# The end of a dense layer by token tile, and the first projection chunk of the next layer by token tile

## The diff under test

In the dense layer the last group's up chunk now stands ahead of the down chunk before the last, and the last three halves (one of that down chunk, two of the last) are multiplied tile by tile. Their activations and the last half's rounded weights have buffers of their own. Tile 0's transposes for layer 1 stand in TensorE's list ahead of tile 1's last half. In layer 1 VectorE makes the remainders of the first two weight halves in new buffers between the residual's steps, the residual's steps go by tile, fourteen idle transposes go, and the first projection chunk is multiplied tile by tile.

```diff
+DENSE_CHUNKS[-3:-1] = [DENSE_CHUNKS[-2], DENSE_CHUNKS[-3]]
...
+        last_w = DENSE_GROUPS[-1][1]
+        a_hi_last, a_lo_last = (nc.alloc_sbuf_tensor_at(name, [P, NT, last_w], F32R, offset=xT_at + 4 * (KD * SEQ + n * NT * last_w))
+                                for n, name in enumerate(("a_hi_last", "a_lo_last")))
+        w_hi_last = rounded("w_hi_last", [P, last_w * D // (2 * P)], TMP0)
+
+        def rounded_half(q, last):
+            return w_hi_last if last else w_hi[q % SPLIT_BUFS]
+
+        in_lo_first = [nc.alloc_sbuf_tensor_at("in_lo_first0", [P, SLOT // 2], F32R, offset=xT_at),
+                       rounded("in_lo_first1", [P, SLOT // 2], PROJ0 + 2 * SLOT)]
...
+                    if L > 0 and j == 0:
+                        act_e.wait_ge(lo_ready, 2 * DENSE_IN_SLOT_3 + 2)
                     src, w = projection_half(L, j)
                     nc.scalar.copy(in_hi[j % 2][:, 0:w], src).then_inc(in_hi_ready, 1)
...
-                if L > 0:
-                    act_e.wait_ge(lo_ready, 2 * DENSE_IN_SLOT_3 + 2)
                 projection_rounded(0)
                 if L > 0:
                     projection_rounded(1)
-                    residual_squares(2 * L)
-                for t in range(NT):
+                for t in range(NT):
+                    if L > 0:
+                        residual_squares(2 * L, (t,))
                     for h in range(2):
                         bank_read(act_e, (L, "norm1", t, h))
...
+                        to = a_hi_last if T > 1 and u == len(widths) - 1 else a_hi
+                        nc.scalar.copy(to[:, t if T > 1 else u % 2, 0:w], ps[:, turn_bank(t), 0:w]).then_inc(a_hi_ready, 1)
...
+            def add_dense(t):
+
+                dve.wait_ge(dense_done, 1)
+                if t == NT - 1:
+                    dve.wait_ge(half_done, DENSE_HALVES)
+                for h in range(2):
+                    v = x[:, t, 512 * h:512 * h + 512]
+                    ins = V.tensor_tensor(v, v, ps[:, 4 + 2 * t + h, :], ALU.add)
+                ins.then_inc(x_dense, 1)
...
+                def weights_remainder(j):
+
+                    src, w = projection_half(L, j)
+                    dve.wait_ge(in_hi_ready, L * IN_HALVES + j + 1)
+                    to = in_lo_first[j] if L > 0 and j < 2 else in_lo[j % 2]
+                    V.tensor_tensor(to[:, 0:w], src, in_hi[j % 2][:, 0:w].bitcast(F32), ALU.subtract).then_inc(in_lo_ready, 1)
+
+                if L == 0:
+                    normed_turned(L, "norm1", 0)
+                    tokens_remainder(0, 0)
+                    normed_turned(L, "norm1", 1)
+                    tokens_remainder(1, 0)
+                else:
+                    weights_remainder(0)
+                    add_dense(0)
+                    weights_remainder(1)
+                    residual_scaled(2 * L, 0)
+                    normed_turned(L, "norm1", 0)
+                    tokens_remainder(0, 0)
+                    add_dense(1)
+                    tokens_remainder(0, 1)
+                    residual_scaled(2 * L, 1)
+                    normed_turned(L, "norm1", 1)
+                    tokens_remainder(1, 0)
+                    tokens_remainder(1, 1)
                 for j in range(IN_HALVES):
...
+                        if swapped and q == 2 * len(chunks) - 3:
+                            hidden(len(widths) - 1, q - 2)
...
-            for t in range(NT):
-                dve.wait_ge(dense_done, 1)
-                if t == NT - 1:
-                    dve.wait_ge(half_done, DENSE_HALVES)
-                for h in range(2):
-                    v = x[:, t, 512 * h:512 * h + 512]
-                    ins = V.tensor_tensor(v, v, ps[:, 4 + 2 * t + h, :], ALU.add)
-                ins.then_inc(x_dense, 1)
             mixers(1)
...
+            def project_first_by_tile(L):
+
+                rows = KD // 2
+                for t in range(NT):
+                    if t > 0:
+                        turned_norm(L, (t,))
+                    key = (L, "proj", 0, t)
+                    bank_taken_over(pe, key)
+                    b = ps[:, bank(key), :]
+                    for half in range(2):
+                        wh, wl = (v[half][:, :].rearrange("p (k w) -> p k w", k=rows) for v in (in_hi, in_lo_first))
+                        pe.wait_ge(in_hi_ready, L * IN_HALVES + half + 1)
+                        pe.wait_ge(n_lo_ready, 4 * L + 2 * t + half + 1)
+                        for k in range(rows):
+                            for n, part in enumerate((n_hi, n_lo)):
+                                mm(b, part[:, rows * half + k, P * t:P * t + P], wh[:, k, :],
+                                   start=(half == 0 and k == 0 and n == 0), stop=False)
+                        pe.wait_ge(in_lo_ready, L * IN_HALVES + half + 1)
+                        for k in range(rows):
+                            ins = mm(b, n_hi[:, rows * half + k, P * t:P * t + P], wl[:, k, :],
+                                     start=False, stop=(half == 1 and k == rows - 1))
+                        if half == 1:
+                            done(ins, key)
+                        elif t == NT - 1:
+                            ins.then_inc(in_used, 1)
...
-                if L > 0:
-                    keep_busy(14, 0)
-                turned_norm(L)
+                if L == 0:
+                    turned_norm(L)
+                else:
+                    project_first_by_tile(L)
                 for c in range(SPLIT_CHUNKS - 1):
-                    project_split(L, c)
...
-                        pe.wait_ge(a_lo_ready, n0 + (u + 1) * T)
+                        if not (T > 1 and m == len(chunks) - 1):
+                            pe.wait_ge(a_lo_ready, n0 + (u + 1) * T)
                         if u % span == 0 and y_free:
                             y_free(u // span)
-                    if T > 1 and m == len(chunks) - 1:
+                    if T > 1 and m == len(chunks) - 2:
+                        products(2 * m, kind, u, 0)
+                        turn_hidden(u + 1)
                         for t in tiles:
-                            for half in range(2):
-                                products(2 * m + half, kind, u, half, (t,))
-                        continue
+                            products(2 * m + 1, kind, u, 1, (t,))
+                            pe.wait_ge(a_lo_ready, n0 + (u + 2) * T)
+                            products(2 * m + 2, kind, u + 1, 0, (t,))
+                            if t == tiles[-1]:
+                                before_last_tile()
+                            products(2 * m + 3, kind, u + 1, 1, (t,))
+                        break
...
+                inputs_split=dense_inputs_split, before_last_tile=lambda: turned_norm(1, (0,)))
```

More of the change, by code:

```diff
@@ L916, in turned @@
                         w = widths[u]
-                        nc.scalar.copy(a_hi[:, t if T > 1 else u % 2, 0:w], ps[:, turn_bank(t), 0:w]).then_inc(a_hi_ready, 1)
+                        to = a_hi_last if T > 1 and u == len(widths) - 1 else a_hi
+                        nc.scalar.copy(to[:, t if T > 1 else u % 2, 0:w], ps[:, turn_bank(t), 0:w]).then_inc(a_hi_ready, 1)
                 for m, (kind, u) in enumerate(chunks):
@@ L939, in ffn_rounded_parts @@
                             turned(len(widths) - 1)
-                        nc.scalar.copy(w_hi[q % SPLIT_BUFS][:, 0:w], src[:, w * half:w * half + w]).then_inc(hi_ready, 1)
+                        to = rounded_half(q, T > 1 and q == 2 * len(chunks) - 1)
+                        nc.scalar.copy(to[:, 0:w], src[:, w * half:w * half + w]).then_inc(hi_ready, 1)
                         for step in extra.get(q, ()):
@@ L1158, in latent_heads @@
                 V.tensor_tensor(x2, r[:, 2], r[:, 3], ALU.add).then_inc(mla_ready, 1)
+            def add_dense(t):
[6 more added lines that the diff above has]
+                ins.then_inc(x_dense, 1)
             def mixers(L):
-                for t in range(NT):
-                    residual_scaled(2 * L, t)
                 if L == 0:
+                    for t in range(NT):
+                        residual_scaled(2 * L, t)
                     setup_gains()
@@ L1178, in mixers @@
                         turned_mixer_inputs(L, 0)
[L1179 to L1183, removed]
+                    if L == 0 or j > 1:
+                        weights_remainder(j)
+                    if (L, j) == (0, 0):
                         tokens_remainder(0, 1)
@@ L1430, in turned @@
                         dve.wait_ge(a_hi_ready, n + 1)
-                        V.tensor_tensor(a_lo[:, b, 0:w], ps[:, turn_bank(t), 0:w], a_hi[:, b, 0:w].bitcast(F32),
+                        last = T > 1 and u == len(widths) - 1
+                        hi, lo = (a_hi_last, a_lo_last) if last else (a_hi, a_lo)
+                        V.tensor_tensor(lo[:, b, 0:w], ps[:, turn_bank(t), 0:w], hi[:, b, 0:w].bitcast(F32),
                                         ALU.subtract).then_inc(a_lo_ready, 1)
```

(34 more changed lines are left out.)

## The computation

```python
def swiglu(h, w_gate, w_up, w_down):
    return (jax.nn.silu(h @ w_gate) * (h @ w_up)) @ w_down
...
    for layer in range(DEPTH):
        h = rmsnorm(x, mix_norm[layer])
        proj = h @ w_in[layer]
...
        x = x + merged @ w_out[layer]
        h = rmsnorm(x, ffn_norm[layer])
        if layer % 2 == 0:
            j = layer // 2
            x = x + swiglu(h, dense_w_gate[j], dense_w_up[j], dense_w_down[j])
```

## Baseline

| | |
|---|---|
| time, median of 3 | 1719.94 us (1719.81 to 1720.07) |
| profiled execution | 1720.95 us |
| span of its trace | 1719.2 us |
| TensorE busy | 1681.7 us, 98% |
| VectorE busy | 1267.4 us, 74% |
| ScalarE busy | 1003.7 us, 58% |
| mean granted TensorE clock | 0.993 |

### Its profile

One profiled execution on the slowest core, in us unless ns is written; L12 is line 12 of the kernel. 1 busy time (PEld: TensorE's weight loads), 2 busy tenths in 40 slices (PEclk: granted clock), 3 DMA queues, 4 the chain that ended last, 5 costly groups with the idle time before them and its releaser, 6 DMA issues.

```text
span 1719.2 us, 18912 instructions
## 1 busy us (share of the span) xinstructions
PE 1681.7 (98%) x7764; PEld 1306.0 (76%) x7764; DVE 1267.4 (74%) x1138; ACT 1003.7 (58%) x925; POOL 60.4 (4%) x88
## 2 busy tenths in 40 slices
PE   9999999999899999989999999999999999999998
PEld 7766557888787655678888888888888888888886
DVE  5655546444456544678998988988988989989887
ACT  4433435343334345357777777777777777777774
POOL 1100000000001100000000000000000000000002
PEclk9999999999999999989999999999999999999999
DMA  9454236453344622679999999999999999999992
GB/s 311 164 175 150 67 122 247 170 195 123 138 154 162 225 67 99 241 278 388 356 376 383 360 378 386 360 382 376 363 389 376 363 388 368 375 382 357 383 373 99
DMA packets 205779, 475.09 MB, mean 276 GB/s; under 512 B 7131, under 2 KB 21057, under 8 KB 205688
## 3 DMA queue, kind: packets, MB, share of 16 engines
q1 hardware_dynamic: 201908, 462.76, 74.3%
q0 software_dynamic: 2624, 9.44, 1.5%
q10 hardware_dynamic: 1156, 1.61, 0.3%
HBM read 468.01 MB, written 5.79 MB: 276 GB/s over the span
## 4 chain that ended last, share of the span: by engine, by line
PE 88%; DVE 6%; ACT 2%; issue 1%; DMA 1%; POOL 1%; DVEq 0%; ACTq 0%
PE ps L2095 59%; PE ps L1724 7%; PE ps L1752 5%; PE ps L2026 3%; PE ps L1759 3%; DVE w_lo L1463 2%; PE ps L2124 1%; PE ps L2046 1%; ACT w_hi L940 1%; PE ps L1859 1%; PE ps L1803 1%; PE ps L1845 1%; PE ps L1892 1%; PE ps L2053 1%; DMA arena<-in_dense_w_gate_dram 0%
## 5 line engine op out<-in xcount | busy, mean ns | idle before, releaser
L1463 DVE TENSOR_TENSOR w_lo<-arena,w_hi 128x2048 fp32r<-128x2048 f32 (+1 forms) x366 | 828.7, 2274 | 177.7 <-ACT w_hi L940 176.8
L940 ACT CAST w_hi<-arena 128x2048 fp32r<-128x2048 f32 (+1 forms) x366 | 694.1, 1897 | 224.5 <-PE ps L2095 224.5
L2095 PE MATMUL ps<-w_hi,e_hi 128*128 128x512 f32 x896 | 356.7, 398 | 0.0
L2095 PE MATMUL ps<-w_hi,e_lo 128*128 128x512 f32 x896 | 351.0, 392 | 0.0
L2095 PE MATMUL ps<-w_lo,e_hi 128*128 128x512 f32 x896 | 241.4, 391 | 0.0
L2095 PEld LDWEIGHTS ps<-w_lo,e_hi 128*128 128x128 f32 x896 | 168.4, 188 | 37.0
L2095 PEld LDWEIGHTS ps<-w_hi,e_lo 128*128 128x128 f32 x896 | 168.6, 188 | 35.1
L2095 PEld LDWEIGHTS ps<-w_hi,e_hi 128*128 128x128 f32 x896 | 168.5, 188 | 34.8
L2095 PE MATMUL ps<-w_hi,a_hi 128*128 128x512 f32 x532 | 167.8, 397 | 3.0 <-DVE a_lo L1431 3.0
L2095 PE MATMUL ps<-w_hi,a_lo 128*128 128x512 f32 x532 | 165.5, 392 | 0.0
L2095 PE MATMUL ps<-w_lo,a_hi 128*128 128x512 f32 x532 | 142.2, 392 | 0.0
(11 more groups left out here) (342 smaller groups left out, 1760.0 us busy)
## 6 DMA issues: line engine op xcount, KB each, us to landing
arena<-in_moe_w_gate_dram SPq DMA_DIRECT2D x56, 2048.0 KB, 10.6
arena<-in_moe_w_up_dram SPq DMA_DIRECT2D x56, 2048.0 KB, 10.7
arena<-in_moe_w_down_dram SPq DMA_DIRECT2D x56, 2048.0 KB, 9.9
arena<-in_w_in_dram SPq DMA_DIRECT2D x19, 2048.0 KB, 8.0
arena<-in_dense_w_gate_dram SPq DMA_DIRECT2D x5, 2048.0 KB, 7.9
arena<-in_dense_w_up_dram SPq DMA_DIRECT2D x5, 2048.0 KB, 8.9
arena<-in_dense_w_down_dram SPq DMA_DIRECT2D x5, 2048.0 KB, 7.7
arena<-in_nsa_cmp_w_dram SPq DMA_DIRECT2D x4, 2048.0 KB, 8.8
```

The costliest lines, as they stand in the source:

```text
L940: nc.scalar.copy(w_hi[q % SPLIT_BUFS][:, 0:w], src[:, w * half:w * half + w]).then_inc(hi_ready, 1)
L1463: V.tensor_tensor(w_lo[q % SPLIT_BUFS][:, 0:w], src[:, w * half:w * half + w], w_hi[q % SPLIT_BUFS][:, 0:w].bitcast(F32), ALU.subtract).th ...
L2095: ins = mm(out_, lhs, rhs, start=(opening and k == 0 and n == 0), stop=(closing and k == rows - 1 and n == len(which) - 1))
```

## Measured

Change in run time: +0.25%.

| | before | after |
|---|---|---|
| time, median of 17 runs | 1719.81 us (1717.92 to 1721.33) | 1723.44 us (1722.00 to 1725.26) |
| ratio to before | | 1.0025, 95% interval 1.0018 to 1.0031 |
| profiled execution | 1720.95 us | 1722.78 us |
| span of its trace | 1719.2 us | 1721.0 us |
| TensorE busy | 1681.7 us | 1677.7 us |

The changed kernel is slower by 3.6 us in the medians. Its span is only 1.8 us longer, because this execution reached the change 1.32 us sooner: the first product of the last gate chunk starts at 431.82 instead of 433.14. So both traces are read over one stretch, from that product to the first product of the second projection chunk. That is 53.80 us before (433.14 to 486.94) and 57.13 us after (431.82 to 488.95): +3.33 us. What lies behind the stretch is equal within 0.2 us (1719.2 - 486.94 = 1232.26, and 1721.0 - 488.95 = 1232.05).

The account below looks back on a forecast made before the run. A serial chain at the dense layer's end, not TensorE, was taken to bound the kernel there. Projection start +1.0, between the tiles +2.8 and clock -0.4 summed to +3.4 us: 1723.4 us, range 1720.6 to 1725.8.

Parts of the forecast that it names:

- the frame: End of the dense layer into layer 1: a serial chain behind the weights' load bounds the kernel; the change keeps it.
- The load and the dense half: Dense layer's end: 1.5 us of TensorE waits saved, last remainder about 1.5 us sooner, projection weights landing near 462.2.
- Tile 0's chain: Layer 1's start: weight remainders around tile 0's additions, then the scaling; tile 0's transposes near 470.8, 0.5 us later.
- The six last products and the projection's start: Behind tile 0's transposes: six products cost about 2.6 us at 1.2 GHz, projection starts near 475.0, +1.0 us.
- The gap between the tiles: Layer 1's first projection chunk: tile 1's transposes, gains, rounding and remainder lie between the tiles' products, +2.8 us.
- The clock: TensorE at layer 1's projection: clock low until about 477.8, falling on two products fewer, -0.4 us.
- The strongest way to no loss: Clock back as soon as TensorE resumes: 3.2 us off transposes and products, ending at 1720.1 us; no chance of its own.

Follow-up runs that it names:

- the first four experiments: Changed kernel with layer 1 put back: 1717.20 us; residual's steps first: 1714.95; tile 0's addition before the first weight remainder: 1722.71; wait filled with 76 idle transposes: 1721.34.
- the last two experiments: Changed kernel with layer 1's first projection chunk multiplied for both tiles half by half: 1728.35 us; with tile 0's transposes behind tile 1's last six products: 1725.11 us.

## Review

### Why the prediction held in its sum, and where its steps missed

The forecast was 1723.4 us and the time is 1723.44 us.

Below, "the stretch" runs from the first product of the dense layer's last gate chunk to the first product of layer 1's second projection chunk: 53.80 us before, 57.13 us after.

**The main cause.** In the changed kernel tile 0's residual still waits for layer 1's first weights, so that going by tile does not let layer 1 start any sooner, and what the new order adds behind the weights' landing is lost in full. With the dense layer's half of the change alone the kernel took 1717.20 us, ratio 0.9982 (0.9972 to 0.9991), and the stretch 50.57 us. So the reordered dense chunks are a gain of 3.2 us over the stretch, and layer 1's half takes back 6.6: 2.86 us because the first projection product starts later, 2.85 us of waiting between tile 0's and tile 1's products, and 0.85 us more because the clock is low for longer in the chunk's products. Most of the later start comes from VectorE's list. Tile 0's addition stands behind the first weight remainder, and ScalarE idled 1.75 us for it; the second remainder then held up GpSimd, whose operation on the sum of squares took 0.98 us instead of 0.19.

Two lists bind tile 0 to the weights' load. ScalarE squares it only behind the rounding of both weight halves, as in the kernel before, and VectorE adds it behind the first weight remainder, which is new. With only the addition moved ahead of that remainder TensorE's wait for tile 0 fell from 9.75 to 8.56 us and the kernel took 1722.71 us, since ScalarE's order stayed. With the residual's steps put ahead of the weights' in both lists, and the rest of the change kept, that wait vanished (4.6 us of shorter ones are left), the stretch took 48.00 us and the kernel 1714.95 us, ratio 0.9967 (0.9955 to 0.9980) to before. What ScalarE's order is worth alone was not measured. The forecast had the frame right: it said that the change keeps the chain behind the landing and lengthens it.

**The load and the dense half.** The forecast let the load be issued 1.5 us sooner and land 7.8 us later. On before's time axis (the later trace runs 1.32 us early) it was issued at 454.13, 1.85 us sooner, and its rounding began at 461.64 instead of 463.75: 2.1 us sooner. Right in kind, 0.6 us small.

**Tile 0's chain.** Tile 0's transposes were forecast at 470.8 on that axis and came at 470.79, through two misses that cancel. VectorE's second weight remainder was to end at 470.0, with tile 0's scaling right behind it. It ended 0.7 us sooner (467.94 on the later trace's own axis), but the scaling began 0.72 us behind it, at 468.66, since GpSimd's first small operation, 0.19 us in the kernel before, took 0.98 us and ended at 467.99. The forecast had no such wait. With the addition moved ahead of the first remainder the same operation took 1.64 us and again ended 0.06 us behind the second. The Trainium skill, "SBUF — State Buffer", section "Who interferes with whom", has it that a VectorE instruction with two SBUF inputs contends with a GpSimd instruction that reads SBUF, through a shared read interface. The traces agree: the remainder reads the weights and their rounded part, both in SBUF, and with the dense half alone, where VectorE did nothing then, the operation took 0.19 us.

**The six last products and the projection's start.** The forecast made tile 1's six last dense products 2.6 us at low clock and the projection's start 1.0 us later than before; the products took 2.33 us (471.09 to 473.42) and the start was 0.74 us later (41.60 us into the stretch against 40.86).

**The gap between the tiles.** Tile 1's transposes, gains, rounding and remainder were to cost 2.8 us between the tiles' products; it was 2.85. It is no loss of going by tile as such: with both tiles multiplied together and the residual still by tile the kernel took 1728.35 us, and TensorE waited 4.33 us for tile 1.

**The clock.** This is the step that failed. The forecast kept the clock low until about 477.8 on before's axis and let it stay full afterwards, which was to save 0.4 us. It came back about 3.5 us sooner than that, at 472.9 on the later trace's own axis, in the midst of the six products. It stayed full for all of tile 0's products, and fell again for tile 1's, from 483.2 to 486.6, behind the gap. Tile 0's 24 products took 5.52 us; with the forecast clock they would have taken about 1.4 us more, an estimate from the forecast's own times (2.8 us at half speed). Tile 1's took 7.16 us where 5.6 is the time at full clock. What is left of the sum is 3.33 - 0.74 - 2.85 = -0.26 us against the forecast -0.4, so two errors of about one and a half microseconds nearly cancelled. The closeness of the total, 1723.44 against 1723.4 us, is in part luck.

With 76 idle transposes in TensorE's wait the clock stayed at 2.4 GHz and the kernel took 1721.34 us, so low clock costs the changed kernel some 2 to 3 us in all. The Trainium skill, "TensorE: Matmul & The Clock Gate", section "What's actually happening", says that the watch on TensorE's activity runs free of the kernel, so that the turning point varies. By that, single profiles can differ here without a cause in the kernel: with tile 0's addition moved ahead no second fall was seen behind the same gap of 2.85 us.

The timed executions show this spread, and how much of the result it is. Of 27 executions of the kernel before beside the first four experiments, the six with a mean granted clock of 0.995 or 0.996 took 1717.14 to 1717.41 us, and the eleven with 0.991 or 0.992 took 1719.95 to 1721.65. No execution of the changed kernel was above 0.993. With its wait filled, the four at 0.996 took 1719.84 to 1720.54 us. So with the clock equally high the change still costs about 2.8 us (1720.0 against 1717.2 in the mean): it is not made by the clock. The kernel with the residual's steps first had 0.995 or 0.996 in all six executions; against those of the kernel before at that clock it gains some 2.4 us (1714.9 against 1717.2 in the mean), and the rest of its 5 us in the medians goes with the clock. Where in the program the single executions lose their clock is not known. Beside the last two experiments, on another chip, six of eight executions of the kernel before had 0.996 and took 1717.76 to 1719.04 us.

**The strongest way to no loss.** The clock being back as soon as TensorE resumes was priced at 3.2 us, to end at 1720.1 us. The filled wait is nearly that case, and gave 1721.34 us with a ratio of 1.0007 (0.9997 to 1.0017). The mechanism was sound; over the stretch it was worth 2.5 us instead of 3.2.

### What to carry to other kernels

Before moving work early on an engine, look at what it waits for: a step that needs a load still under way holds up everything behind it in that engine's list, here an addition whose inputs had been ready for 9 us. Put the steps that are ready first, and the step that waits for the load last. And follow the chain through every engine: with the addition alone moved ahead on VectorE the wait fell by 1.2 us, as ScalarE still rounded weights ahead of the next step; with both lists reordered it went.

Going by tile pays only if the tile's whole chain is free to run ahead; judge the halves of such a change alone, since here one gained 3.2 us over the stretch and the other lost 6.6. And compare executions at like granted clock before a gain of a few microseconds is put down to an order of steps.

### What the runs showed of the hardware

A GpSimd operation on 128x1 numbers took 0.19 us alone and 0.98, 1.24 and 1.64 us when it was issued while VectorE subtracted two SBUF tiles of 128x2048; each time it ended 0.04 to 0.06 us after VectorE's instruction. In the kernel before it took 0.62 us for tile 1, while VectorE scaled tile 0 (469.45 to 470.20), and ended 0.05 us after that. GpSimd's spans in a profile are rough, so the few hundredths are not exact. Here is the case of 1.24 us, with the residual's steps first:

```profile
465.54 2.29 DVE L1202 TENSOR_TENSOR in_lo_first<-arena,in_hi 128x2048 fp32r<-128x2048 f32 x1
...
466.63 1.24 POOL L630 TENSOR_SCALAR ssum<-ssum 128x1 f32<-128x1 f32 x1 [6.41 <-ACT xn L720]
```

How soon the full clock came back after TensorE resumed differed from trace to trace. Behind the long wait it took about 3.5 us in the changed kernel (469.47 to 472.9) and 4.6 us with tile 0's addition moved ahead (469.72 to 474.3), where transposes and six products followed one another in both. It took 7.5 us in the kernel before, with a wait of 0.78 us in between (470.25 to 477.8), and 9.2 us where tile 0's transposes stood behind tile 1's products and 1.47 us of idling lay between (469.95 to 479.1). That the short waits delay it is not shown, as each is one trace. The stretch of the last one, still at 0.61:

```profile
476.00:480.00 4.00, 4.00 (x12) 3.10 (x11) 0.75 (x1) 0.00 (x0) 0.53 (x1) 0.61 0.08 28
```
